# The router on the raw residual, with the first tile's routing inside the last output product

**Profile.** The page is one execution under the profiler, slowest core; times in us unless marked ns, Lnnn a source line. Parts: engine busy times, 40 slices in busy tenths (PEclk is TensorE's granted clock), DMA queues, the critical chain, the costliest instruction groups (busy, mean ns, idle before and its releaser), DMA issues.

```text
span 1293.1 us, 14834 instructions
## 1 busy us (share of the span) xinstructions
PE 1230.8 (95%) x6225; PEld 567.5 (44%) x6225; DVE 288.8 (22%) x697; ACT 203.1 (16%) x402; POOL 92.6 (7%) x184
## 2 busy tenths in 40 slices
PE   8999999999999999999999999898989999898986
PEld 5446887888543333333433333333333323232321
DVE  2997216413221011110111101010201101010101
ACT  3114537600110011010110101010000101010100
POOL 1474810000000000000000000000000000000000
PEclk9999999999998999999999999999999999999998
DMA  9831518365869999999999999999999999999994
GB/s 298 291 130 67 152 27 287 118 264 180 363 255 400 396 425 425 425 427 426 426 426 424 427 425 424 425 424 427 426 425 426 425 427 426 424 425 425 425 425 176
DMA packets 70888, 453.94 MB, mean 351 GB/s; under 512 B 14734, under 2 KB 16840, under 8 KB 38056
## 3 DMA queue, kind: packets, MB, share of 16 engines
q1 hardware_dynamic: 70688, 452.96, 85.8%
q10 hardware_dynamic: 136, 0.03, 0.0%
HBM read 449.70 MB, written 1.05 MB: 349 GB/s over the span
## 4 chain that ended last, share of the span: by engine, by line
PE 56%; DMA 30%; DVE 8%; SPq 2%; ACT 2%; issue 1%; POOL 1%; PEldq 0%; DVEq 0%; POOLq 0%; ACTq 0%; PEld 0%
DMA arena<-in_w_mlp 29%; PE ps L1217 23%; PE ps L1050 10%; PE ps L1252 8%; PE ps L1191 4%; PE ps L1268 3%; DVE arena L1389 3%; PE ps L1132 2%; SPq L408 2%; PE ps L1229 1%; PE ps L1237 1%; DVE sq L1389 1%; PE ps L1292 1%; SPq L439 1%; PE ps L907 1%
## 5 line engine op out<-in xcount | busy, mean ns | idle before, releaser
L1217 PE MATMUL ps<-arena 128*64 128x512 f32 x2048 | 472.3, 601 | 23.9 <-DMA arena<-in_w_mlp 22.5
L1217 PEld LDWEIGHTS ps<-arena 128*64 128x64 f32 x2048 | 138.1, 137 | 305.8 <-issue 267.5
L1252 PE MATMUL ps<-arena 128*64 128x512 f32 x1024 | 232.5, 598 | 15.6 <-DMA arena<-in_w_mlp 15.6
L1763 DVE TENSOR_SCALAR arena<-ps 128x512 f32<-128x512 f32 x32 | 22.1, 691 | 772.7 <-PE ps L1229 772.7
L1050 PE MATMUL ps<-arena 128*128 128x256 f32 x704 | 155.4, 380 | 1.0 <-ACT arena L705 0.9
L1252 PEld LDWEIGHTS ps<-arena 128*64 128x64 f32 x1024 | 70.2, 137 | 164.1 <-issue 142.0
L1050 PEld LDWEIGHTS ps<-arena 128*128 128x128 f32 x704 | 132.6, 190 | 21.5 <-issue 4.1
L907 PE MATMUL ps<-arena 128*128 128x512 f32 x224 | 96.7, 592 | 0.0
L1191 PEld LDWEIGHTS ps<-arena 128*128 128x128 f32 x512 | 59.5, 192 | 24.3 <-issue 24.3
L1191 PE MATMUL ps<-arena 128*128 128x128 f32 x512 | 65.3, 281 | 0.0
L907 PEld LDWEIGHTS ps<-arena 128*128 128x128 f32 x224 | 42.3, 190 | 51.9 <-issue 51.9
(11 more groups left out here) (207 smaller groups left out, 656.7 us busy)
## 6 DMA issues: line engine op xcount, KB each, us to landing
arena<-in_w_mlp SPq DMA_DIRECT2D x192, 2048.0 KB, 40.1
arena<-in_w_in SPq DMA_DIRECT2D x10, 2048.0 KB, 7.8
arena<-in_w_mem_kv SPq DMA_DIRECT2D x2, 2048.0 KB, 12.4
arena<-in_w_br_swa SPq DMA_DIRECT2D x2, 2048.0 KB, 12.3
arena<-in_w_out SPq DMA_DIRECT2D x2, 2048.0 KB, 8.7
arena<-in_w_in SPq DMA_DIRECT2D x2, 1024.0 KB, 10.1
arena<-in_w_br_ssm SPq DMA_DIRECT2D x1, 2048.0 KB, 7.6
arena<-in_w_br_mem SPq DMA_DIRECT2D x1, 2048.0 KB, 7.9
```

Source lines behind the costliest of these rows:

```text
L1217: ins = mm(ps[SLOTS * h:SLOTS * h + SLOTS, H0 + n, :], hgT[:, k, SLOTS * par:SLOTS * par + SLOTS], w[:, 512 * q:512 * q + 512], start=(k = ...
L1252: ins = mm(ps[SLOTS * o:SLOTS * o + SLOTS, b, :], src[:, 2 * (q // 2) + i, SLOTS * (q % 2):SLOTS * (q % 2) + SLOTS], w[:, 512 * o:512 * o ...
```

**Starting point.**

| what | value |
| --- | --- |
| median of three runs | 1294.54 us |
| the profiled execution's own time | 1294.85 us |
| its span in the trace | 1293.1 us |
| TensorE matmuls busy | 1230.8 us (95%) |
| VectorE busy | 288.8 us (22%) |
| ScalarE busy | 203.1 us (16%) |
| GpSimd busy | 92.6 us (7%) |
| HBM read | 449.70 MB |
| mean granted clock of TensorE | 0.994 of full |

**Computes.**

```python
def rmsnorm(x, g, eps):
    y = x * lax.rsqrt(jnp.mean(x * x, axis=-1, keepdims=True) + eps)
    return y * g

x = x + merged @ w_out
h = rmsnorm(x, ffn_norm_g, 1e-5)
logits = h @ w_router + b_router
top_vals, top_idx = lax.top_k(logits, 4)
top_w = softmax(top_vals)
comb = sum(one_hot(top_idx, 32) * top_w[..., None], axis=1)
for e in range(32):
    hid = h @ w1[e] + b1[e]                     # 1024 x 2048
    glu = minimum(hid[:, ::2], 7.0)
    lin = clip(hid[:, 1::2], -7.0, 7.0)
    act = glu * sigmoid(1.702 * glu) * (lin + 1.0)
    out += comb[:, e:e+1] * (act @ w2[e] + b2[e])   # 1024 x 1024
x = x + out
```

**Change tried.** The norm's weights are multiplied into the router's matrix once, ahead. TensorE transposes the raw residual `xres`, and the reciprocal root (`ss`) multiplies the logits. `h2` becomes the residual times the norm's weights without the root, written by GpSimd; the root is put into the one-hots instead. The squares are taken half a tile at a time. The four picks are marked by replacing the top four logits and comparing. The first tile's transposes stand inside `o10`; its logits, the second tile's first four transposes and the first tile's counts stand inside `o11`. The gather of the first pair is done in two halves, first tile first, the first tile's part between the second tile's steps. The exponentials are taken over all 32 logits and masked. The biases of the second matrices get a semaphore of their own.

```diff
@@ -86,10 +86,12 @@
 JOBS += MEM_STEPS + ["y0", "y1"] + SWA_STEPS
 JOBS += [f"br{b}{i}" for b in (1, 0, 2) for i in range(4)]
 
-JOBS += ["o00", "o01", "o10", "hT00", "hT01", "o11", "logit0", "hT10", "hT11", "logit1", "pos"]
-BANK = {name: n % 8 for n, name in enumerate(JOBS)}
-TURN = {name: n // 8 + 1 for n, name in enumerate(JOBS)}
-TURNS = [len([n for n in range(len(JOBS)) if n % 8 == b]) for b in range(8)]
+ROUTING = {"o00": 0, "o01": 1, "o10": 2, "hT00": 3, "hT01": 4, "logit0": 5, "o11": 0, "pos": 1, "hT10": 3,
+           "hT11": 4, "hT12": 2, "logit1": 5}
+BANK = {name: n % 8 for n, name in enumerate(JOBS)} | ROUTING
+JOBS += list(ROUTING)
+TURN = {name: len([m for m in JOBS[:n + 1] if BANK[m] == BANK[name]]) for n, name in enumerate(JOBS)}
+TURNS = [len([m for m in JOBS if BANK[m] == b]) for b in range(8)]
 
...
@@ -422,7 +424,7 @@
                 load_block(n)
 
             wait_full(sp, "gg1")
-            sp.dma_start(wr_sb, w_router.rearrange("(j p i) n -> p j (i n)", p=P, i=2)).then_inc(router_in, 16)
+            sp.dma_start(wr_sb, w_router.rearrange("(k p) n -> p k n", p=P)).then_inc(wr_in, 16)
             load_block(17)
 
             w1v = w_mlp1.rearrange("e (j p i) n -> e j p (i n)", p=P, i=2)
...
@@ -597,9 +597,27 @@
                 if k < NCHUNK - 2:
                     link(ins)
             ins.then_inc(scan_done, 1)
-            for t in range(TT):
-                pool.wait_ge(sq_done, 5 + t)
-                rstd(ss[:, t:t + 1], 1, D, NORM_EPS)
+
+            def gained(t, n):
+
+                wait_emptied(pool, f"o{t}{n}")
+                pool.tensor_tensor(h2[:, t, 512 * n:512 * n + 512].rearrange("p (j i q) -> p j i q", j=2, i=2),
+                                   xres[:, t, 512 * n:512 * n + 512].rearrange("p (j q i) -> p j i q", j=2, i=2),
+                                   g_ffn[:, 512 * n:512 * n + 512].rearrange("p (j q i) -> p j i q", j=2, i=2),
+                                   ALU.mult).then_inc(h2_ready, 1)
+
+            pool.wait_ge(gf_in, 16)
+            gained(0, 0)
+            for t in range(TT):
+                first, second = ss[:, 2 * t:2 * t + 1], ss[:, 2 * t + 1:2 * t + 2]
+                if t == 1:
+                    gained(1, 0)
+                pool.wait_ge(sq_done, 5 + 2 * t)
+                link(pool.tensor_scalar(first, first, 1.0 / D, NORM_EPS, ALU.mult, ALU.add))
+                pool.wait_ge(sq_done, 6 + 2 * t)
+                link(pool.tensor_scalar(first, second, 1.0 / D, first, ALU.mult, ALU.add))
+                pool.tensor_tensor(first, first, half[:, 0:1], ALU.pow).then_inc(rstd_done, 1)
+                gained(t, 1)
 
 
         @block.scalar
...
@@ -773,22 +792,28 @@
                     .then_inc(bank_free[BANK[f"y{h}"]], 1)
             run(SWA_STEPS)
 
-            for t in range(TT):
-                act.wait_ge(resid_ready, t + 1)
-                act.wait_ge(sq_done, 4 + t)
-                nc.scalar.activation(at(8, D), xres[:, t, :], ACT.Square,
-                                     accum_out=ss[:, t:t + 1]).then_inc(sq_done, 1)
-                if t == 0:
-                    for h in range(2):
-                        empty(f"hT0{h}", h2T[:, 4 * h:4 * h + 4, 0:P],
-                              bank(f"hT0{h}").rearrange("p (k n) -> p k n", k=4))
+            def residual_square(t, n):
+
+                wait_emptied(act, f"o{t}{n}")
+                act.wait_ge(sq_done, 4 + 2 * t + n)
+                nc.scalar.activation(at(40, 512), xres[:, t, 512 * n:512 * n + 512], ACT.Square,
+                                     accum_out=ss[:, 2 * t + n:2 * t + n + 1]).then_inc(sq_done, 1)
+
+            def picked_exp(t):
+
+                act.wait_ge(top_ready, t + 1)
+                nc.scalar.activation(lg_exp[:, t, :], lg[:, t, 0:EXPERTS], ACT.Exp,
+                                     bias=topw[:, t, 4:5]).then_inc(topexp_done, 1)
+
+            residual_square(0, 0)
+            residual_square(0, 1)
             for h in range(2):
-                empty(f"hT1{h}", h2T[:, 4 * h:4 * h + 4, P:SEQ],
-                      bank(f"hT1{h}").rearrange("p (k n) -> p k n", k=4))
-            for t in range(TT):
-                act.wait_ge(top_ready, t + 1)
-                nc.scalar.activation(topw[:, t, 0:TOPK], top[:, t, 0:TOPK], ACT.Exp, bias=topw[:, t, 4:5],
-                                     accum_out=topw[:, t, 5:6]).then_inc(topexp_done, 1)
+                empty(f"hT0{h}", h2T[:, 4 * h:4 * h + 4, 0:P], bank(f"hT0{h}").rearrange("p (k n) -> p k n", k=4))
+            residual_square(1, 0)
+            empty("hT10", h2T[:, 0:4, P:SEQ], bank("hT10").rearrange("p (k n) -> p k n", k=4))
+            picked_exp(0)
+            residual_square(1, 1)
+            empty("hT12", h2T[:, 6:8, P:SEQ], bank("hT12")[:, 0:SEQ].rearrange("p (k n) -> p k n", k=2))
 
 
             def gather_half(i, n, b=TB):
@@ -812,6 +837,8 @@
             def moe(p, first_pass):
                 gather_half(p * 16, 0)
                 gather_half(p * 16, 1, YB)
+                if first_pass:
+                    picked_exp(1)
 
                 def slots_transposed(i):
                     act.wait_ge(scT_full, i + 1)
...
@@ -1123,53 +1150,85 @@
             for i in range(4):
                 w = wait_block("mem").rearrange("p (k n) -> p k n", k=4)
                 channel_major(f"br2{i}", w, y_memT, (2 * i, 2 * i + 1), 4)
-            def out_product(t, n):
+            def out_product(t, n, between={}):
                 w = wait_block(f"out{n}").rearrange("p (k n) -> p k n", k=KD)
                 o = begin(f"o{t}{n}")
                 for k in range(KD):
                     if (t, n) == (0, 0) and k % 2 == 0:
                         pe.wait_ge(merged_ready, k // 2 + 1)
                     ins = mm(o, merged[:, k, P * t:P * t + P], w[:, k, :], start=(k == 0), stop=(k == KD - 1))
-                end(ins, f"o{t}{n}")
-
-            def h2_transposes(t):
-                for h in range(2):
-                    pe.wait_ge(h2_ready, W1_UNITS * t + 2 * h + 2)
-                    transposes(f"hT{t}{h}", [h2[:, t, P * k:P * k + P] for k in range(4 * h, 4 * h + 4)])
-
-            def logits(t):
-                for h in range(2):
-                    wait_emptied(pe, f"hT{t}{h}")
-                o = begin(f"logit{t}")
-                for k in range(KD):
+                    if k == KD - 1:
+                        end(ins, f"o{t}{n}")
+                    if k in between:
+                        between[k]()
+
+            def residual_transposes(name, t, ks):
+                wait_emptied(pe, f"o{t}{ks[0] // 4}")
+                transposes(name, [xres[:, t, P * k:P * k + P] for k in ks])
+
+            def logits(t, ks, sources):
+                for name in sources:
+                    wait_emptied(pe, name)
+                o = begin(f"logit{t}") if ks[0] == 0 else bank(f"logit{t}")
+                for k in ks:
                     ins = mm(o[:, 0:EXPERTS], h2T[:, k, P * t:P * t + P], wr_sb[:, k, :],
                              start=(k == 0), stop=(k == KD - 1))
-                end(ins, f"logit{t}")
-
-            for t, n in ((0, 0), (0, 1), (1, 0)):
-                out_product(t, n)
-            h2_transposes(0)
-            out_product(1, 1)
-            pe.wait_ge(router_in, 32)
-            logits(0)
-            keep_clock(begin("hT10"), 20)
-            h2_transposes(1)
-            logits(1)
-            keep_clock(begin("pos"), 12)
-
-            pe.wait_ge(chosen_ready, 2)
-            pe.wait_ge(consts, 3)
-            o = begin("pos")
-            mm(o[:, 0:32], before_bf[:, :], chosen[:, 0, :], start=True, stop=True, skip_group_check=True)
-            mm(o[:, 32:64], before_bf[:, :], chosen[:, 1, :], start=True, stop=False, skip_group_check=True)
-            mm(o[:, 32:64], ones_bf[:, :], chosen[:, 0, :], start=False, stop=True, skip_group_check=True)
-            mm(o[:, 64:96], ones_bf[:, :], chosen[:, 0, :], start=True, stop=False, skip_group_check=True)
-            end(mm(o[:, 64:96], ones_bf[:, :], chosen[:, 1, :], start=False, stop=True, skip_group_check=True), "pos")
-            pe.wait_ge(late_in, 5 * 16)
-            for b in range(8):
+                if ks[-1] == KD - 1:
+                    end(ins, f"logit{t}")
+
+            def first_places():
+
+                pe.wait_ge(chosen_ready, 1)
+                pe.wait_ge(consts, 3)
+                o = begin("pos")
+                mm(o[:, 32:64], ones_bf[:, :], chosen[:, 0, :], start=True, stop=False, skip_group_check=True)
+                mm(o[:, 64:96], ones_bf[:, :], chosen[:, 0, :], start=False, stop=False, skip_group_check=True)
+                mm(o[:, 0:32], before_bf[:, :], chosen[:, 0, :], start=False, stop=True,
+                   skip_group_check=True).then_inc(pos0_full, 1)
+
+            def first_gather(t, n, b):
+
+                for k in range(4):
+                    ins = mm(ps[:, b, P * k:P * k + P], h2[:, t, P * (4 * n + k):P * (4 * n + k) + P],
```

(197 more changed lines are left out.)

2 lines of the change are left out of this document (removed).

**Estimate beforehand.** The prediction took the weights' stream, restarted by the first expert product, to bound the kernel. Its terms, 5.15 + 1.9 + 1.3 - 2.6 = 5.7 us earlier, led to 1288.8 us, range 1286.3 to 1291.3 us.

**Outcome.** Change in run time: -0.44%.

The changed kernel takes 1287.77 us (median of five runs, 1287.12 to 1289.79), beside 1294.03 us for the kernel before in the same runs. The ratio is 0.9956, with a 95% interval of 0.9944 to 0.9968: 4.1 to 7.2 us less. The profiled execution took 1287.12 us, its span is 1285.4 us (before: 1293.1).

What follows compares the result with a forecast made beforehand.

Steps and rivals of the forecast that it cites:

- The weights' stream sets the end, and follows the first expert product: Experts' products: weight transfers at 424 GB/s set the pace; bringing the first expert product forward moves the end by as much.
- The last output product ends 2.6 us later: Last output product: ends about 2.6 us later, with first tile's logits (1.87 us), four transposes and counts inside it.
- Normalizing, transposing, copying and logits, 5.15 us, leave the path: Second tile's routing, 350.92 to 356.07: these steps go, 5.15 us, since the raw residual is routed while the root is computed.
- the shorter square: Second tile's routing: with shorter selection and one-hot, a shorter square gives perhaps 1.3 us more, an estimate.
- The gather gives 1.9 us, the other steps 1.3: Before the first expert: half the 3.74 us gather goes, 1.9 us; shorter square, selection and one-hot give perhaps 1.3.
- The sum, 5.7 us: Start of the experts: 5.15 + 1.9 + 1.3 - 2.6 = 5.7 us, so the first expert product starts near 358 us.
- The way to the other side: Output product: pieces wait for each other, gaps halve the clock, gain more than lost, near 1296 us; slower had chance 0.05.

**Why the prediction held, and which step was mis-sized.**

The main cause, shown: the first expert's first product starts 5.05 us earlier (358.75 in place of 363.80 us), and the stream of weights, which fills the DMA engines at 424 GB/s from 731 us until its end, restarts 5.06 us earlier (362.44 in place of 367.50 us). With 44 idle transposes put ahead of that product it started 4.77 us later and the span grew by 4.9 us; with the same transposes put ahead of expert 8 the span didn't change (1285.4 us).

**The weights' stream sets the end, and follows the first expert product.** Right, by those two runs. The chain of waits draws TensorE up to 724 us in the changed kernel, and a reader of the chain alone would have charged the later 5 us in full.

**The last output product ends 2.6 us later.** Right: it ended 2.42 us later.

**Normalizing, transposing, copying and logits, 5.15 us, leave the path.** The mechanism was right and the size too large. The second tile's selection started at 354.19 in place of 356.07 us; with the 2.42 us of the later output product that is 4.30 us taken away. Of these the shorter square, which the prediction counted elsewhere, has 0.52 us: the root was ready 2.73 us behind the last output product in place of 3.25. So the term of 5.15 us measured 3.78. The prediction let the root come last, and it didn't: the root was ready at 352.78 us and the logits at 354.09, because TensorE was also gathering the first tile in between (1.05 and 1.06 us). When the second tile's last four transposes were made to wait for the GpSimd product that follows the root, TensorE stood still for 2.42 us, the clock was 0.56 over the next 6.6 us, and the first expert product came 4.62 us later, 2.68 of them by the wait and 1.94 behind it; the kernel took 1291.67 us.

**The gather gives 1.9 us, the other steps 1.3.** From the second tile's selection to the first expert product 7.73 us became 4.56, so 3.17 us: 1.72 for the gather (from its start to the expert's product, 1.95 us in place of 3.67) and 1.45 for the selection and the one-hots. With the square's 0.52 us the other steps gave 1.97, more than the 1.3 that the prediction called an estimate. The gather's part isn't free: with the whole gather put back behind the one-hots the first expert product came only 0.83 us later, because its first half no longer stood ahead of the second tile's logits.

**The sum, 5.7 us.** The traces give 3.78 + 1.72 + 1.97 - 2.42 = 5.05 us for the start of the experts: a term that was 1.37 us too large was half made up by one that was 0.67 too small. The measured 6.26 us between the medians, or 5.7 us by the ratio, holds more than that: around the biases of the second matrices the granted clock dips to about half for some microseconds (0.50 from 413 to 416 us before, 0.56 from 407 to 410 us after), and behind it the transfers run short: 371 GB/s from 403 to 435 us before, 402 after. The transfers fall right behind the dip: to 82 GB/s from 418 to 421 us before, to 265 from 412 to 415 us after. The executions of one kernel seem to differ in it: the changed kernel took 1287.12 to 1287.77 us at a mean granted clock of 0.996 or 0.997 and 1289.27 to 1289.79 us at 0.993 or 0.994. Among the executions at 0.997, the kernel before took 1291.95 to 1292.89 us (eight, median 1292.57) and the changed one 1287.12 and 1287.77 us: 5.1 us between 1292.57 and their mean, near the 5.05 us of the start. This is no controlled comparison: the eight ran beside the experiments and not beside these two, and the mean is over the whole execution. The prediction named no term for the dip; that its 1288.8 us lies only 1.0 us above the median is in part luck. Whether the change itself makes the dip shorter stays open: of eight traces, one for each kernel, five have it and three don't, and two of those three differ from the changed kernel only by idle transposes, which in one of them come only at 570 us, behind the stretch in question. TensorE's idle time between 403 and 435 us is 0.6 us in all eight. The new semaphore of these biases was not tried alone.

**The way to the other side** was that waits inside the output product lower the clock. It didn't happen in the changed kernel: TensorE was busy for all 14.00 us from 336 to 350 us, and its clock is 1.00 up to 362 us. But the danger was real. With nothing inside the last output product TensorE paused for 1.59 us, its clock was 0.57 of full for the next 7.5 us, and the kernel took 1293.25 us; with 14 idle transposes in the pause the clock stayed full and it took 1290.08 us. So the first tile's work inside the output product earns its place mostly as work that leaves no pause: of the 3.79 us by which the first expert product came later without it, 2.74 were the pause's clock, and the order itself has at most 1.05 us of this start. Between the medians of the filled and the changed kernel there are 2.31 us; how much of the rest is the dip stays open. The Trainium skill, "TensorE: Matmul & The Clock Gate", section "What's actually happening", says that the gate has two states, 1.2 and 2.4 GHz, set by how busy the engine has lately been; the values of 1.00 and 0.50 in these windows agree, and 0.56 and 0.57 are means over windows that hold both.

**What to carry to other kernels.**

Where a stream of weights sets the end and its ring stands full, look for the first instruction that frees a slot: what moves that one moves the end, and here a wait of the same length at 570 us cost nothing, whatever the chain of waits shows. When a dependency is taken off the path, ask which engine's queue then comes last; here TensorE's order did, and moving half of the gather ahead, which made the last gather 1.79 us shorter, brought the first expert product only 0.83 us forward. Undo a reordering with the engine's pauses filled before believing what its overlap is worth: here 2.74 of 3.79 us were the clock.

**What the runs showed of the hardware.**

A pause of 1.59 us on TensorE, after a few microseconds of small products, was followed by some 7 us near half clock (0.57 on the mean), and one of 2.42 us by 6.6 us at 0.56; in the kernel before, pauses up to 0.7 us in the same place were not, and neither was one of 1.41 us among the first expert's long products (clock 1.00 from 381 to 403 us). The section "HAM oscillation — how this bites in real kernels" of the Trainium skill's page "TensorE: Matmul & The Clock Gate" tells of waits between groups of matmuls that lower the clock in this manner; there the wait is for a transfer, here it was for VectorE's selection and for GpSimd's product.

VectorE's comparison of two 128x32 tiles took 1.32 and 1.34 us, in the two kernels in which it fell beside GpSimd's 1.49 and 1.52 us product, and 0.19 us where it did not. In the first of them the product ran from 350.21 to 351.70 us and the comparison from 350.43 to 351.75. The Trainium skill's page "SBUF — State Buffer" (section "Who interferes with whom") says that a VectorE instruction with two SBUF inputs contends with a GpSimd instruction that reads SBUF, because the second input comes through a read interface that the two share, and that the shared ports are locked exclusively. The ends of the two instructions, 0.05 us apart in both kernels, agree with it.
